# One pass over gate/up, a down product one expert later, and 16 KB rows of down weights in a mixture-of-experts layer

### Which function is being tuned?

```python
SEQ, D_MODEL, D_FF, N_EXPERTS, TOP_K = 512, 1024, 1024, 32, 4
# w_gate_up (32, 1024, 2048), w_down (32, 1024, 1024), f32
def moe_ffn(h, w_router, b_router, w_gate_up, b_gate_up, w_down, b_down):
    logits = h @ w_router + b_router
    top_vals, top_idx = lax.top_k(logits, TOP_K)
    gates = jax.nn.softmax(top_vals, axis=-1)
    ...
    def expert_block(args):            # xb: up to 128 rows routed to expert e
        xb, e = args
        gu = xb @ w_gate_up[e] + b_gate_up[e]
        gate = jnp.minimum(gu[:, 0::2], 7.0)
        up = jnp.clip(gu[:, 1::2], -7.0, 7.0)
        act = gate * jax.nn.sigmoid(1.702 * gate) * (up + 1.0)
        return act @ w_down[e] + b_down[e]
    ...                                # weighted by gates, summed per token
```

### Which lines change?

Gate/up now makes one pass over the four pieces for all 2048 columns, and releases a piece as it goes; the further groups come ahead of it as a block of their own. The down product of expert i-1 stands behind the gate/up product of expert i, in three portions with the transposes between, and the stream of pieces is put in that order. The transposed activations have two buffers. The down weights are loaded with four adjacent rows (16 KB) per partition, which was two times two rows (8 KB each); to fit that order each half of the gate/up columns is taken as two quarters that alternate in chunks of four columns. VectorE and ScalarE follow the new order.

```diff
-        actT = part(big[:, 5120:6144], 4, 2, P)
+        actT = [part(big[:, o:o + 1024], 4, 2, P) for o in (5120, 10240)]
...
+        def quarter(cols, q):
+            half = cols[:, q // 2 * 1024:(q // 2 + 1) * 1024]
+            return half.rearrange("p (i h c) -> p i h c", h=2, c=4)[:, :, q % 2, :]
...
+        STREAM = [(0, j) for j in range(4)]
+        for s in range(1, NE + 1):
+            if s < NE:
+                STREAM += [(s, j) for j in range(4)]
+            STREAM += [(s - 1, j) for j in (4, 5)]
+        place_of = {piece: n for n, piece in enumerate(STREAM)}
...
-                    src = w_down[which, (j - 4) * 512:(j - 3) * 512, :].rearrange("a (q p r) c -> p (a q) (r c)", q=2, r=2)
-                    dst = part(ring[:, ORDER[place], :], 2, 2 * D)
+                    src = w_down[which, (j - 4) * 512:(j - 3) * 512, :].rearrange("a (p r) c -> p (a r c)", r=4)
+                    dst = ring[:, ORDER[place], :]
...
+                i, j = STREAM[n - SLOTS]
                 if j < 4:
                     sp.wait_ge(gu_free, 4 * i + j + 1)
                 else:
                     sp.wait_ge(down_free, 2 * i + j - 3)
...
             act.wait_ge(count_ready, 1)
-            for i in range(NE):
+            flags = [None] * NE
+            for i in range(NE + 1):
                 if i == FIXED:
                     act.wait_ge(order_ready, 1)
-                more = act.value_load(more_sb[0:1, i:i + 1], min_val=0, max_val=1)
-                sigmoid(i, 0)
-                act.wait_ge(turned, 2 * i + 1)
-                copy_pair(0).then_inc(act_ready, 1)
-                with act.If(more):
-                    quad_sigmoid(i)
-                with act.Else():
-                    act.sem_inc(quad_s, 2)
-                sigmoid(i, 1)
-                act.wait_ge(turned, 2 * i + 2)
-                with act.If(more):
-                    copy_quads()
-                    copy_pair(1).then_inc(act_ready, 1)
-                with act.Else():
-                    copy_pair(1).then_inc(act_ready, 1)
+                if i < NE:
+                    flags[i] = act.value_load(more_sb[0:1, i:i + 1], min_val=0, max_val=1)
+                    sigmoid(i, 0)
+                    sigmoid(i, 1)
+                    with act.If(flags[i]):
+                        quad_sigmoid(i)
+                    with act.Else():
+                        act.sem_inc(quad_s, 2)
+                    act.wait_ge(turned, 2 * i + 1)
+                    copy_pair(0, i % 2).then_inc(act_ready, 1)
                 if i > 0:
-                    act.wait_ge(scattered, i * 16)
-                act.wait_ge(down_free, 2 * i + 2)
-                with act.If(more):
-                    quad_y(i % 4)
-                    pair_y(i % 4)
-                with act.Else():
-                    act.sem_inc(y_part, 4)
-                    pair_y(i % 4)
+                    if i > 1:
+                        act.wait_ge(scattered, (i - 1) * 16)
+                    act.wait_ge(down_free, 2 * i - 1)
+                    with act.If(flags[i - 1]):
+                        quad_y((i - 1) % 6)
+                    with act.Else():
+                        act.sem_inc(y_part, 4)
+                if i < NE:
+                    act.wait_ge(turned, 2 * i + 2)
+                    with act.If(flags[i]):
+                        copy_quads(i % 2)
+                        copy_pair(1, i % 2).then_inc(act_ready, 1)
+                    with act.Else():
+                        copy_pair(1, i % 2).then_inc(act_ready, 1)
+                if i > 0:
+                    act.wait_ge(down_free, 2 * i)
+                    pair_y((i - 1) % 6)
...
-            def pair_act(i, p):
-                if p == 0:
-                    dve.wait_ge(gu_done, i + 1)
-                else:
-                    dve.wait_ge(gu_free, i * 4 + 4)
-                pairs = sc_bank[p][:, :].rearrange("p (n r) -> p n r", r=2)
-                nc.vector.tensor_scalar(g_tile[p], pairs[:, :, 0], LIMIT, None, ALU.min).then_inc(g_ready, 1)
-                nc.vector.tensor_scalar(u_tile[p], pairs[:, :, 1], LIMIT, -LIMIT, ALU.min, ALU.max).then_inc(gu_used, 1)
-                dve.wait_ge(gu_used, i * 2 + (p + 1))
-                nc.vector.scalar_tensor_tensor(out=u_tile[p], in0=u_tile[p], scalar=1.0, in1=g_tile[p], op0=ALU.add,
-                                               op1=ALU.mult).then_inc(u_step, 1)
-                dve.wait_ge(u_step, i * 2 + (p + 1))
-                dve.wait_ge(s_ready, i * 2 + (p + 1))
-                nc.vector.tensor_tensor(act_rows[p], u_tile[p], act_rows[p], ALU.mult).then_inc(rows_ready, 1)
+            def pair_read(i):
+                dve.wait_ge(gu_free, i * 4 + 4)
+                for p in range(2):
+                    pairs = sc_bank[p][:, :].rearrange("p (n r) -> p n r", r=2)
+                    nc.vector.tensor_scalar(g_tile[p], pairs[:, :, 0], LIMIT, None, ALU.min).then_inc(g_ready, 1)
+                    nc.vector.tensor_scalar(u_tile[p], pairs[:, :, 1], LIMIT, -LIMIT, ALU.min, ALU.max).then_inc(gu_used, 1)
+
+            def pair_act(i):
+                for p in range(2):
+                    dve.wait_ge(gu_used, i * 2 + (p + 1))
+                    nc.vector.scalar_tensor_tensor(out=u_tile[p], in0=u_tile[p], scalar=1.0, in1=g_tile[p], op0=ALU.add,
+                                                   op1=ALU.mult).then_inc(u_step, 1)
+                for p in range(2):
+                    dve.wait_ge(u_step, i * 2 + (p + 1))
+                    dve.wait_ge(s_ready, i * 2 + (p + 1))
+                    nc.vector.tensor_tensor(act_rows[p], u_tile[p], act_rows[p], ALU.mult).then_inc(rows_ready, 1)
 

...
+            flags = [None] * NE
+            for i in range(NE + 1):
+                if i < NE:
+                    flags[i] = dve.value_load(more_sb[0:1, i:i + 1], min_val=0, max_val=1)
+                    pair_read(i)
+                    if i + 2 < NE:
+                        dve.wait_ge(idx_done, i + 4)
+                        nc.vector.tensor_reduce(gate[(i + 2) % 6][:], slot_bank[0:BLK, 3:6], AX.X, ALU.add)
+                    pair_act(i)
+                    with dve.If(flags[i]):
+                        quad_act(i)
+                    with dve.Else():
+                        dve.sem_inc(quad_g, 2)
+                        dve.sem_inc(quad_step, 4)
+                        dve.sem_inc(quads_ready, 1)
+                    if i + 2 < NE:
+                        read_idx(idx[(i + 2) % 6], i + 3)
+                    if i + 1 < NE:
+                        read_xt(i + 1, (i + 1) % 2)
+                if i > 0:
+                    dve.wait_ge(down_free, 2 * i - 1)
+                    if i > 1:
+                        dve.wait_ge(scattered, (i - 1) * 16)
+                    with dve.If(flags[i - 1]):
+                        quad_y(i - 1, (i - 1) % 6)
+                    with dve.Else():
+                        dve.sem_inc(quad_read, 1)
+                    dve.wait_ge(down_free, 2 * i)
+                    pair_y((i - 1) % 6)
...
             def quad_gu(i, f, x):
-                if f == 0:
-                    await_y(i)
+                if f == 0 and (not isinstance(i, int) or i > 1):
+                    pe.wait_ge(quad_read, i - 1 if isinstance(i, int) else i)
                 for q in range(4):
                     nc.tensor.matmul(quad_bank[f][q * QUAD:(q + 1) * QUAD, :], onehot_of(i, QUAD),
-                                     bgu3[:, q * 512:(q + 1) * 512], start=True, stop=False)
+                                     quarter(bgu3, q), start=True, stop=False)
                 for k in range(KD):
                     w = gu_tile(slot_of(i, k // 2))
+                    if k % 2 == 0:
+                        await_part(i, k // 2)
                     for q in range(4):
                         nc.tensor.matmul(quad_bank[f][q * QUAD:(q + 1) * QUAD, :],
                                          x[:, k, PAIR + f * QUAD:PAIR + (f + 1) * QUAD],
-                                         w[:, k % 2, q * 512:(q + 1) * 512], start=False, stop=(k == KD - 1))
+                                         quarter(w[:, k % 2, :], q), start=False, stop=(k == KD - 1))
+
+            def pair_gu(i, x):
+                for p in range(2):
+                    for h in range(2):
+                        q = 2 * p + h
+                        nc.tensor.matmul(sc_bank[p][h * PAIR:(h + 1) * PAIR, :], onehot_of(i, PAIR),
+                                         quarter(bgu3, q), start=True, stop=False)
+                for k in range(KD):
+                    w = gu_tile(slot_of(i, k // 2))
+                    if k % 2 == 0:
+                        await_part(i, k // 2)
+                    for p in range(2):
+                        for h in range(2):
+                            q = 2 * p + h
+                            last = nc.tensor.matmul(sc_bank[p][h * PAIR:(h + 1) * PAIR, :], x[:, k, 0:PAIR],
```

(149 more changed lines are left out.)

97 lines of the change are left out of this document (42 added, 55 removed).

### What does the profiler show before the change?

One profiled execution on the slowest core, in us unless ns is written; L12 is line 12 of the kernel. 1 busy time (PEld: TensorE's weight loads), 2 busy tenths in 40 slices (PEclk: granted clock), 3 DMA queues, 4 the chain that ended last, 5 costly groups with the idle time before them and its releaser, 6 DMA issues.

```text
span 1436.2 us, 18998 instructions
## 1 busy us (share of the span) xinstructions
PE 1311.2 (91%) x6926; PEld 517.4 (36%) x6926; DVE 470.3 (33%) x1292; ACT 261.3 (18%) x598; POOL 135.9 (9%) x182
## 2 busy tenths in 40 slices
PE   7999997988799999979898979989898989998983
PEld 4445545555233333323232323333232323232321
DVE  2024446536532332313232322223231323232212
ACT  2034445331010111101010101011010101010102
POOL 1000000045010001000000101010100000010100
PEclk9999998999799999999999999999999999999997
DMA  8131111045799999999999999999999999999993
GB/s 294 58 118 59 59 59 59 1 157 231 262 414 384 400 394 393 407 396 403 396 402 401 395 396 392 406 395 406 401 394 400 391 390 404 402 395 399 394 368 130
DMA packets 57277, 452.67 MB, mean 315 GB/s; under 512 B 10089, under 2 KB 10089, under 8 KB 24145
## 3 DMA queue, kind: packets, MB, share of 16 engines
q1 hardware_dynamic: 47360, 424.88, 73.0%
q0 software_dynamic: 6176, 16.79, 4.9%
q10 hardware_dynamic: 3600, 9.07, 1.7%
HBM read 438.24 MB, written 16.79 MB: 317 GB/s over the span
## 4 chain that ended last, share of the span: by engine, by line
PE 69%; DMA 26%; DVE 2%; ACT 1%; issue 1%; SPq 0%; POOLq 0%; DVEq 0%; ACTq 0%
DMA ring<-in_w_gate_up_dram 24%; PE bank L1464 22%; PE bank L1511 9%; PE bank L1488 8%; PE bank L1264 8%; PE bank L1346 4%; PE bank L1261 4%; PE bank L1526 4%; PE bank L1424 2%; PE bank L1284 1%; PE bank L1321 1%; PE bank L1303 1%; PE bank L1454 1%; PE bank L1494 1%; DMA h_rows<-ring 1%
## 5 line engine op out<-in xcount | busy, mean ns | idle before, releaser
L1464 PE MATMUL bank<-ring,big 128*64 128x512 f32 x2048 | 484.0, 617 | 63.4 <-DMA ring<-in_w_gate_up_dram 60.7
L1464 PEld LDWEIGHTS bank<-ring,big 128*64 128x64 f32 x2048 | 144.8, 140 | 343.2 <-issue 250.8
L1511 PE MATMUL bank<-ring,big 128*64 128x512 f32 x1024 | 235.5, 597 | 0.0
L1124 DVE TENSOR_SCALAR big<-bank 128x256 f32<-128x256 f32 x64 | 27.2, 425 | 366.4 <-PE bank L1464 366.4
L1488 PE MATMUL bank<-ring,big 128*32 128x512 f32 x1024 | 118.7, 618 | 0.0
L1264 PE MATMUL bank<-ring 128*128 128x512 f32 x256 | 112.6, 597 | 0.0
L1511 PEld LDWEIGHTS bank<-ring,big 128*64 128x64 f32 x1024 | 68.7, 136 | 121.0 <-issue 114.2
L704 ACT ACTIVATE big<-big 128x256 f32<-128x256 f32 x64 | 26.7, 417 | 364.0 <-DVE big L1124 364.0
L462 POOL TENSOR_TENSOR pausing<-onesrow 1x1 f32<-1x1 f32 x65 | 12.8, 197 | 845.7 <-PE bank L1424 569.1
L1160 DVE TENSOR_SCALAR big<-bank,gate 64x512 f32<-64x512 f32 x32 | 24.1, 752 | 178.6 <-PE bank L1511 178.3
L712 ACT COPY big<-bank 128x256 f32<-128x256 f32 x64 | 24.2, 377 | 281.7 <-PE bank L1494 281.7
(11 more groups left out here) (198 smaller groups left out, 1081.1 us busy)
## 6 DMA issues: line engine op xcount, KB each, us to landing
ring<-in_w_gate_up_dram SPq DMA_DIRECT2D x128, 2048.0 KB, 27.0
ring<-in_w_down_dram SPq DMA_DIRECT2D x64, 2048.0 KB, 25.5
ring<-in_w_in_dram SPq DMA_DIRECT2D x6, 2048.0 KB, 14.4
ring<-in_w_out_dram SPq DMA_DIRECT2D x2, 2048.0 KB, 8.1
ring<-in_x_dram SPq DMA_DIRECT2D x4, 512.0 KB, 6.0
ring<-negc_rows ACTq DMA_DIRECT2D x1, 2048.0 KB, 7.3
h_rows<-ring ACTq DMA_DIRECT2D x4, 512.0 KB, 4.2
acc_rows<-ring ACTq DMA_DIRECT2D x4, 512.0 KB, 10.5
```

Source lines behind the costliest of these rows:

```text
L1464: last = nc.tensor.matmul(sc_bank[p][h * PAIR:(h + 1) * PAIR, :], x[:, k, 0:PAIR], w[:, k % 2, q * 512:(q + 1) * 512], start=False, stop=( ...
L1511: last = nc.tensor.matmul(down_bank[half * PAIR:(half + 1) * PAIR, :], actT[:, q // 2, jj, (q % 2) * PAIR:(q % 2 + 1) * PAIR], w[:, q % 2, ...
```

### How fast was the old version?

| quantity | value |
|---|---|
| median of 3 runs | 1436.76 us |
| profiled execution | 1438.05 us, span 1436.2 us |
| PE busy | 1311.2 us (91%) |
| DVE, ACT, POOL busy | 470.3, 261.3, 135.9 us |
| moved by DMA | 452.67 MB, mean 315 GB/s |
| mean granted TensorE clock | 0.96 |

### What was predicted before the run?

The prediction took the DMA engines to bound the expert stage. From 1436.8 us it took 5 us for fewer packets and 5 us for the earlier end, near 1427 us; range 1411 to 1446 us.

### Faster or slower?

Slower: a run takes 1.1% more time than it did.

| | before | after |
|---|---|---|
| median | 1436.99 us (4 runs) | 1452.61 us (4 runs) |
| profiled execution | 1438.05 us, span 1436.2 us | 1451.18 us, span 1449.0 us |
| ratio after/before | | 1.0111 (95%: 1.0097 to 1.0124) |

The page of the changed kernel, with the DMA view of 400 to 1400 us under it, answers to the earlier trace rows. The columns are as there.

What follows compares the result with a forecast made beforehand.

Steps and rivals of the forecast that it cites:

- in the expert stage the DMA engines set the pace: Expert stage, 400 to 1400 us: DMA moves 397 GB/s, the weight queue alone fills 92.6% of the engines, TensorE has slack.
- already full: Weight queue, middle of the expert stage: gate/up slots freed earlier only lengthen the queue, so nothing is gained.
- stalls of 1 to 3 us per expert: TensorE, each expert: VectorE's steps before the transposes and down product add this, about 65 us in all.
- idle time of 60.7 us: Gate/up matmuls waiting for weights: this idle time and the lower-clock time behind it just take up the added stalls.
- Stalls absorbed in the middle: Expert stage: about 65 us of added TensorE stalls just taken up by 60.7 us idle and lower-clock time.
- The feared case: Expert stage: stalls with lower clock, or slower quarter reads, make TensorE the limit, about 1 us per expert; 1460 us; slower 0.20.
- Fewer, longer packets, 5 us: Down-weight loads: rows of 16 KB instead of 8 KB, 60 x 128 fewer packets over 16 engines, save 5 us.
- The fixed part of 10 ns per packet: Weight queue: assumed fixed part of 437 ns per packet, saving 5 us; at 25 ns it would be 12 us.
- The end, 5 us sooner: End of the expert stage: less TensorE work behind the last landing, so TensorE ends near 1408 instead of 1413.05 us.
- 8 matmuls at 0.222 us: End of the down product: some 8 matmuls remain after the last landing, under 2 us.

### Why was the prediction wrong: the first experts have no queue to draw on?

**The main cause.** In the first experts the new order of work frees ring slots later, and there few loads are queued, so the weight stream runs dry. From 400 to 480 us the changed kernel moved 328 GB/s where the kernel before moved 397. The 18th of the 192 weight pieces still landed on time; the 20th was issued at 455.2 us instead of 429.0, landed 11.0 us late, and the last of all landed 10.4 us late, at 1416.9 instead of 1406.5 us. With the first eight experts put back into the old order and the rest as changed, the kernel took 1440.44 us instead of 1452.61: 12.2 of the 15.6 us gone, and the last piece landed at 1405.5 us.

Two things in the new order bring this about. TensorE stood idle for 10.6 us between 380 and 480 us, 7.7 us of that in one stop after the first expert; before, it was not idle there at all. And the down product of expert 1 comes only behind gate/up of expert 2, whose 14 us of further groups run first, so two down pieces, 4.2 MB, stay in the ring that the old order had freed by then. No run separates the two. As an estimate from these times: without the 7.7 us stop the 20th piece would have been issued at 447.5 us and have landed near 455.4, still 3.3 us later than before. That puts about 8 of the 11 us on the stop. A run in which the stop was 2.9 us longer issued this piece 2.3 us later, which agrees.

**The step that failed: "in the expert stage the DMA engines set the pace", taken for the whole stage, with a queue that is "already full".** The prediction argued from a mean over 400 to 1400 us. In the kernel before TensorE was busy for 80.00 of 80 us from 400 to 480 us, and 118 of the next 120. There a load landed 14.9 us after its issue, against 29.2 us from 600 to 1200 us: at 5.3 us a piece, about three pieces in the queue and not five or six. I set stalls of 1 to 3 us per expert against an idle time of 60.7 us that lies almost wholly later. With 14.2 us of extra TensorE work put into the kernel before at expert 1, the last piece landed 12.1 us late and the kernel took 1454.01 us, 17.3 us more. With the same work at expert 17 the last piece landed no later than before. The 7.1 us that it cost came behind that, about half of them from a lower granted clock (0.68 and 0.66 from 1395 to 1405 us, where gate/up matmuls took 8.8 us that take 5.5 at 1.00).

**The pipeline's fill was left out.** A down product that comes one expert later covers VectorE's work from the second expert on. After expert 0 nothing covers it: between gate/up of expert 0, which ended at 395.1 us, and that of expert 1, which began at 407.1 us, TensorE was idle for 7.7 us. Half of that, 3.8 us, is time in which TensorE waited for nothing that the profile shows, ahead of matmuls that come behind a run-time branch over the further groups. The page Runtime: NRT & Kernel Launch of the Trainium skill, section Instruction fetch mechanics, says that a taken branch to code outside the fetched window makes the sequencer fetch it first. The trace agrees in place and sign, with 3.8 us at this branch here and 6.2, 6.4 and 6.7 us in three variants of the kernel, but it does not show the fetch itself. Moving the transposes of expert 0 behind expert 1 left the time as it was (1452.95 us), as 6.2 us of such time stood at this place then.

**Stalls absorbed in the middle: right.** From 480 to 1390 us the changed kernel ran at 397 GB/s against 399, with its DMA share at 1.00. With the stop moved to expert 8, TensorE idled 9.4 of 40 us while 405 GB/s arrived. The feared case, a TensorE that limits every expert (1460 us), did not come.

**Fewer, longer packets, 5 us: wrong, it is nothing.** With 16 KB rows and the alternating quarters alone the kernel took 1437.55 us against 1436.74 (ratio 1.0005, 0.9995 to 1.0014). 15720 packets took the 93.1% of the engines that 20445 had taken. The fixed part of 10 ns per packet was my assumption. The DMA page of the Trainium skill (DMA: Bandwidth & Descriptors, section Why small descriptors are slow) has a fixed overhead of about 3 cycles per packet, which it works out to 27% for a descriptor of 256 bytes. The trace agrees in that at 8 KB nothing of it is left to save. The strided reads cost nothing either: 618 ns per gate/up matmul, 617 before.

**The end, 5 us sooner: wrong, it was 3 us longer.** The prediction had the last piece land by 1406 us, and before it did, at 1406.5. It then left TensorE 2 us of work behind that landing; it was 9.5 us, and had been 6.5. The reason is a slip in the changed kernel: it reordered the stream and the slots but left TensorE's waits on the old count, so each gate/up piece waited for the piece two places later. In the trace of the changed kernel gate/up matmuls are released by loads of down weights. With the waits put on their own pieces TensorE ended 4.4 us behind the last landing and the kernel took 1446.84 us, 5.8 us less. The rest of the miss is a count: 8 matmuls at 0.222 us were taken for the work behind the last landing, but 0.222 us is the time of one record, 8 matmuls leave 16 records, and these took 3.7 us.

**Open.** The share of the stop and that of the two held pieces are an estimate. The late waits and the start overlap: 5.8 and 12.2 us add up to more than the 15.6 us lost. No run combined the two repairs, nor was the order of the pair and the further groups turned round by itself.

### What carries over to other kernels?

A stream that is full on average says nothing of its first and last pieces: cut the stage into short stretches and see in each which engine has no idle time and how many loads are queued, for a slot that comes free late where the queue is short is not given back. To see whether a stream has lost time, compare when the same piece lands: a dip in the bytes per stretch can leave every landing where it was. When a product is put one iteration later, cost the first iteration, in which nothing covers the chain, count the slots that it holds for longer, and start the new order only once the queue has slack. When the order of a stream changes, renumber its waits as well as its slots: a wait that names a later piece breaks nothing and shows only as a wrong releaser in the trace.

### What was unexpected about the hardware?

- 2 MB loads in rows of 8 KB and of 16 KB cost the DMA engines the same: 228.82 MB in 20445 packets and 228.94 MB in 15720, each 93.1% of their time.
- f32 matmuls that read their 512 columns in chunks of four, every second chunk, took 618 ns, and 617 ns with adjacent columns.
- Ahead of matmuls that stand behind a branch over two blocks of matmuls, TensorE had nothing to do for 3.8, 6.2, 6.4 and 6.7 us in four kernels where nothing was queued ahead of it, and the profile shows nothing that it waited for. From 460 us on, with matmuls queued ahead, the same place cost the changed kernel 24.5 us in 13 times, 1.9 us each.
- 14.2 us of extra TensorE work cut the stream to 285 GB/s for 20 us in the middle of the stage, and yet the pieces behind it landed within 1.3 us of their times without it or sooner, the last one at 1405.0 us against 1406.5.
- The last 2 MB loads kept landing about 5 us apart, the last one at 1417.5 us, while the mean share of the 16 engines had fallen to 0.45 and then 0.22 from 1405 to 1415 us. That is 7 and then 3.5 of 16 engines' worth of work. It would fit engines that get ahead of one another by pieces, but no view shows single engines.
